# A decoder step with an RWKV-7 branch: VectorE makes the inverse's first operands before the other masked copies

## The chip, the cores and the metric

The kernel runs on one core of one Trainium2 chip. The metric is the time of one execution on the device in microseconds. The kernel before took 2723.53 us, the median of 3 runs (2720.12 to 2726.46).

## The reference

One decoder layer over 288 tokens: 256 prompt tokens and 32 sample tokens (8 sequences of 4). RMSNorm; one wide input projection (`w_in`); a recurrent branch A (causal convolution, gates, a scan); an RWKV-7 branch B with a matrix state; both projected, gated, merged and projected again; a squared-ReLU MLP; a gated per-layer embedding; a last RMSNorm. All in float32.

The change lies in branch B. For each head of 64 channels the reference steps through time:

```python
sa = jnp.einsum('bhij,bhj->bhi', S, -kk_t)
S = (S * w_t[:, :, None, :] + sa[..., None] * b_t[:, :, None, :]
     + v_t[..., None] * k_t[:, :, None, :])
y = jnp.einsum('bhij,bhj->bhi', S, r_t)
```

The kernel does this in chunks of 64 tokens. Within a chunk the step by step correction by `sa` becomes the inverse of a triangular 64x64 matrix (identity minus the strictly lower part of the pair products of `kk` and `b`, each with its decays), one for each head and chunk.

## The kernel before, in words

**Work and order.** The weights come in units of 128 columns (1 MB each). ScalarE makes a rounded high part `wh` of a unit, VectorE the rest `wl`, and TensorE does three products with each of the 16 blocks (`xh,wh`, `xl,wh`, `xh,wl`). The mixing part is a loop over 16 pairs of heads. A step `it` multiplies six units (k, r, v, the recurrent input, its gate, one merge gate) and is cut into 48 slots, eight to a unit. Behind each slot's part of a unit (6 matmuls), TensorE does the stages that the tables `LATE` (pair it - 1) and `EARLY` (pair it) name for that slot. ScalarE and VectorE walk through the same slots and tables in the same order, each in its own queue; between the engines stand only semaphores. So the order on each queue is written out by hand. The steps 2 to 15 are one hardware loop; the last step (`step(KT, "gb", True)`) has `LATE` alone and multiplies units of the other merge gate.

**The stages around the change.** Slot 0 of `LATE` transposes operands and forms `ar`, slot 2 the output gate and the bonus, slot 4 a part of branch A on VectorE. Slot 5 is `pairwise`. TensorE forms the pair products of a pair of heads: bank 4 and bank 5 (one for each head) get, for two groups of 128 tokens, four blocks of 64 columns; banks 2 and 3 get the transposed products, which ScalarE copies to `ab`. VectorE then does, in this order (lines 1337 and 1340 are its helpers `tt_` and `stt`, so that all such instructions carry these two lines; the trace shows `ams` and `am` as `both`, and `tt` and `tn` as `inv`):

1. two masked copies of all four blocks, bank 4 and 5 to `ams` (512 elements a partition each); they count `pair_read`;
2. `tn` = `ab` times the first level's mask;
3. `tt` = the first block of `ams` plus the identity;
4. `am[0]` = `ab` times the second level's mask (`level_masks(0, 1)`);
5. `tn` plus the identity, which counts `tn_ready[0]`;
6. `am[1..4]` (`level_masks(1, 5)`, 1024 elements a partition), which counts `am_ready`.

The inverse has five levels in two halves. `invert1a` (slot 9) multiplies `am[0]` with `tt`, 8 small products (64x64) to bank 5, and waits for `tn_ready[0]`; ScalarE copies the result to `yy`. `invert1b` (slot 10) multiplies `tn` with `yy` and `yy` with `tn`, to bank 5, and VectorE adds both to `inv`, which holds `tt` and `tn`. The levels 2 to 5 do the same at slots 12 to 26. The other blocks of `ams` are first read at slot 28 (`r0`). Bank 5 is next used by `u0` (slot 30), bank 6 by the gates at slot 0 and by `my0` (slot 31).

**What is queued behind them.** At slot 8 VectorE's queue has the token shift (`shift_mix`): three differences into `sd` and `zk`. At slot 9 `EARLY` has `wd`: TensorE multiplies `w2s`, ScalarE squares `zk` (line 1082), loads a table and takes the sigmoid `sigw` (line 1084). At slot 10 `EARLY` has `ad`: TensorE waits for that sigmoid before it writes the product with `a2s` to the same bank 7.

Of the kernel before, what the change touches and what calls it, by code (L numbers as in the profile page):

```python
# [24 lines left out]
ALU = mybir.AluOpType  # L25
ACT = mybir.ActivationFunctionType

P = 128
# [6 lines left out]
HEAD = 64  # L35
CHUNK = 64
# [69 lines left out]
U_PLE = U_FFN + 8 * KT  # L106


STEPS = {"dve_rg": 40, "dve_ch": 32}
ROW_LOADS = 27  # L110
N_INIT = 6
FFN_PLAN = (("up", 0), ("up", 1), ("down", 0), ("up", 2), ("down", 1), ("up", 3), ("down", 2), ("down", 3))
# [52 lines left out]
def program(nc, a):  # L165
    ctx = ExitStack()
    with ctx:
# [6 lines left out]
        bank = [ctx.enter_context(nc.psum_tensor(f"bank{k}", [P, 512], F32)) for k in range(8)]  # L174
# [438 lines left out]
        def _(pe):  # L613
# [99 lines left out]
            def stage(name, p, last):  # L713
# [49 lines left out]
                elif name[:6] == "invert":  # L763

                    l, part, count = int(name[6]), name[7], apart(one)
                    halves = [(q, bank[5], slice(c * CHUNK, (c + 1) * CHUNK)) for q in range(4) for c in range(2)]
                    if part == "a":
                        pe.wait_ge(tn_ready[l - 1], count)
                        if l == 2:
                            pe.wait_ge(am_ready, count)  # L770
                        for q, out, rc in halves:
                            done = mm(out[rc, q * CHUNK:(q + 1) * CHUNK], am[rc, l - 1, q, :], tt[rc, q, :], True, True)
                        done.then_inc(yy_mm, 1)
                    else:
                        pe.wait_ge(yy_read[l - 1], count)
                        for q, out, rc in halves:
                            done = mm(out[rc, q * CHUNK:(q + 1) * CHUNK], tn[rc, q, :], yy[rc, q, :], True, True)
                        if l < 5:
                            for q, out, rc in halves:
                                o = 256 + q * CHUNK  # L780
                                done = mm(out[rc, o:o + CHUNK], yy[rc, q, :], tn[rc, q, :], True, True)
                        done.then_inc(tn_mm, 1)
# [239 lines left out]
        def _(act):  # L1022
# [71 lines left out]
            def stage(name, p):  # L1094
# [9 lines left out]
                elif name == "gate":  # L1104
                    act.wait_ge(gout_mm, one)
                    act.activation(gout[:], bank[4][:, 0:NT], ACT.Copy).then_inc(gout_read, 1)
                elif name == "rg_decay":
                    act.wait_ge(th_ready, one)
                    act.activation(rgr[:], rgr[:], ACT.Exp, scale=dtc[:, NSP8:NSP8 + 1]).then_inc(rg_exp, 1)
                elif name == "rg_root":  # L1110
                    act.wait_ge(m2_ready, one)
                    act.activation(m2[:], m2[:], ACT.Sqrt).then_inc(m_root, 1)
                elif name == "turn":
                    act.wait_ge(turn_mm, one)
                    act.activation(tmb[:].rearrange("p a b -> p (a b)"), bank[2][:], ACT.Copy)
                    act.activation(tmv[:].rearrange("p a b -> p (a b)"), bank[3][:, 0:256], ACT.Copy)
                    turned = bank[3][:, 256:512].rearrange("p (a h j) -> p a h j", a=2, h=2)
                    for h in range(2):
                        ins = act.activation(skv[head_rows(h), :, :], turned[head_rows(h), :, h, :], ACT.Copy)
                    ins.then_inc(turn_read, 1)  # L1120
                elif name == "pairwise":
                    act.wait_ge(pair_mm, 3 * one)
                    for h in range(2):
                        act.activation(ab[:, 2 * h:2 * h + 2, :].rearrange("p a b -> p (a b)"), bank[2 + h][:, 0:2 * CHUNK], ACT.Copy).then_inc(ab_read, 1)
                elif name[:6] == "invert" and name[7] == "a":
                    act.wait_ge(yy_mm, 5 * p + int(name[6]))
                    act.activation(yy[:].rearrange("p a b -> p (a b)"), bank[5][:, 0:256], ACT.Copy).then_inc(yy_read[int(name[6]) - 1], 1)
                elif name == "state_in":
                    act.wait_ge(state_mm, one)
                    for b in range(2):  # L1130
                        act.activation(ms[:, 4 * b:4 * b + 4, :].rearrange("p a b -> p (a b)"), bank[2 + b][:], ACT.Copy).then_inc(state_read, 1)
                elif name == "samp_inv_a":
                    act.wait_ge(syy_mm, one)
                    act.activation(syy[:], bank[3][:, 0:SAMP], ACT.Copy).then_inc(syy_read, 1)
                elif name == "samp_r":
                    act.wait_ge(sr_mm, 2 * p + 1)
                    act.activation(sr[:], bank[3][:, 0:HEAD], ACT.Copy).then_inc(sr_read, 1)
                elif name == "samp_out":
                    act.wait_ge(sr_mm, 2 * one)
                    act.activation(yts[:], bank[3][:, 0:HEAD], ACT.Copy).then_inc(sr_read, 1)  # L1140
                    act.wait_ge(so_mm, 2 * p + 1)
                    act.activation(so[:].rearrange("p b j -> p (b j)"), bank[2][:], ACT.Copy).then_inc(so_ready, 1)
                    act.wait_ge(so_mm, 2 * one)
                    act.activation(yf[:, 0:SAMP], bank[3][:, HEAD:HEAD + SAMP], ACT.Copy)
                elif name[0] == "r" and name[1:].isdigit():
                    c = int(name[1:])
                    rc = slice((c % 2) * CHUNK, (c % 2 + 1) * CHUNK)
                    act.wait_ge(r_mm, NCH * p + c + 1)
                    act.activation(rs[rc, :], bank[4][rc, 0:P], ACT.Copy).then_inc(r_read[c], 1)  # L1149
                elif name == "fin":  # L1150
                    act.wait_ge(y_mm, NCH * one)
                    act.activation(yf[:, SAMP:], bank[7][:, SAMP:NT], ACT.Copy).then_inc(yf_ready, 1)
                    act.wait_ge(fin_mm, one)
                    act.activation(sfin[:], bank[2][:, 0:P], ACT.Copy).then_inc(fin_read, 1)
                elif name == "mean":
                    act.wait_ge(yc_ready, one)
                    act.activation(ysq[:], yc[:], ACT.Square).then_inc(ysq_ready, 1)
                elif name == "var":
                    act.wait_ge(var_ready, one)
                    act.activation(sd[:], sd[:], ACT.Sqrt).then_inc(y_root, 1)  # L1160
# [121 lines left out]
            n = 0  # L1282
# [47 lines left out]
        def _(dve):  # L1330
# [5 lines left out]
            def tt_(out, x, y, op):  # L1336
                return dve.tensor_tensor(out, x, y, op)  # L1337
# [201 lines left out]
            def level_masks(l0, l1):  # L1539

                n = l1 - l0
                masks = cst[:, C_LM + (l0 + 1) * CHUNK:C_LM + (l1 + 1) * CHUNK].rearrange("p (l t) -> p l t", l=n)
                return tt_(am[:, l0:l1], ab[:].unsqueeze(1).to_broadcast([P, n, 4, CHUNK]),
                           masks.unsqueeze(2).to_broadcast([P, n, 4, CHUNK]), ALU.mult)

            def stage(name, p, ch):
# [49 lines left out]
                        dve.wait_ge(xt_saved, 16)  # L1596
                    tt_(rga[:, bass.ds(p, 1), NB:].rearrange("p o t -> p (o t)"), th[:], gg[:], ALU.mult).then_inc(rga_ready, 1)
                elif name == "pairwise":
                    masks = cst[:, C_AM:C_AM + 256].unsqueeze(1).to_broadcast([P, 2, 256])
                    for h in range(2):  # L1600
                        dve.wait_ge(pair_mm, 3 * p + h + 1)
                        tt_(ams[:, 2 * h:2 * h + 2, :], bank[4 + h][:].rearrange("p (g t) -> p g t", g=2), masks, ALU.mult).then_inc(pair_read, 1)
                    dve.wait_ge(ab_read, 2 * one)
                    tt_(tn, ab[:], cst[:, C_LM:C_LM + CHUNK].unsqueeze(1).to_broadcast([P, 4, CHUNK]), ALU.mult).then_inc(ch.sem, ch.one())
                    eye = cst[:, C_ID2:C_ID2 + HEAD].unsqueeze(1).to_broadcast([P, 4, CHUNK])
                    dve.wait_ge(pair_read, 2 * one)
                    tt_(tt, ams[:, :, 0:CHUNK], eye, ALU.add).then_inc(ch.sem, ch.one())
                    if later:
                        dve.wait_ge(yy_mm, 5 * p)
                    level_masks(0, 1)  # L1610
                    dve.wait_ge(ch.sem, ch.so_far())
                    tt_(tn, tn, eye, ALU.add).then_inc(tn_ready[0], 1)
                    level_masks(1, 5).then_inc(am_ready, 1)
                elif name[:6] == "invert" and name[7] == "b":
                    l = int(name[6])
                    dve.wait_ge(tn_mm, 5 * p + l)
                    dve.wait_ge(tn_ready[l - 1], one)
                    n = 512 if l < 5 else 256
                    tt_(inv[:, 0:n], inv[:, 0:n], bank[5][:, 0:n], ALU.add).then_inc(tn_ready[l], 1)
                elif name == "samp_pair":  # L1620
                    dve.wait_ge(spair_mm, one)
                    tt_(sam[:].rearrange("p f t -> p (f t)"), bank[2][:, 0:4 * SAMP], cst[:, C_SAM:C_SAM + 128], ALU.mult).then_inc(ch.sem, ch.one())
# [283 lines left out]
```

## Time and profile before

| what | value |
|---|---|
| median of 3 runs | 2723.53 us |
| profiled execution, its own time | 2723.33 us |
| its span, first to last instruction | 2721.6 us |
| mean granted TensorE clock | 0.984 |
| TensorE busy | 2607.8 us (96%) |
| VectorE busy | 1606.1 us (59%) |
| ScalarE busy | 1128.6 us (41%) |
| GpSimd busy | 87.3 us (3%) |
| chain that ended last | PE 83%, DVE 10% |

PE is TensorE, DVE VectorE, ACT ScalarE, POOL GpSimd. L1337 is line 1337 of the kernel. A matmul's record lasts longer than the time it takes from the next one, since matmuls overlap; instructions of VectorE overlap by a little under 0.1 us. A releaser in brackets is what ended the idle time ahead of an instruction. The granted clock is a share of 2.4 GHz, so 0.50 is 1.2 GHz.

### The profile page before, as it was taken

To read this page: it belongs to the slowest core of one execution; us is meant where nothing else is said; L and a number is where in the kernel's file an instruction comes from. 1 tells how busy PE (TensorE), PEld (TensorE's weight loads), DVE (VectorE), ACT (ScalarE), POOL (GpSimd) and SP (SyncE) were. 2 spreads that over 40 slices of the span, in tenths; PEclk is the share of its full clock that TensorE was granted. 3 is DMA by queue.
4 is the path that set the end of the run, shared out by engine and by line. 5 is a ranking of instruction groups with operands and counts; after the bars stand their busy time and mean duration, and the time that the engine had idled before them with its cause. 6 is when DMAs were issued, how large, how long until landed. Compare 5 with 4: busy or idle time off the path is not lost.

```text
span 2721.6 us, 57790 instructions
## 1 busy us (share of the span) xinstructions
PE 2607.8 (96%) x23100; PEld 2440.5 (90%) x23100; DVE 1606.1 (59%) x2770; ACT 1128.6 (41%) x1514; POOL 87.3 (3%) x59
## 2 busy tenths in 40 slices
PE   5999999999999999999899999999999999999997
PEld 4988888888888888888799999999999999999996
DVE  5666776666667666666444556655444444445654
ACT  3544455444444545444343333444433333333323
POOL 0000000000000000000000000000000000000000
PEclk8999999999999999999999999999999999999998
DMA  5633333333333333334356766555665665665653
GB/s 153 160 99 90 97 97 91 93 91 102 99 88 85 100 91 96 96 93 105 85 154 189 218 188 168 166 162 164 169 169 156 169 168 157 170 168 159 174 141 96
DMA packets 699658, 361.60 MB, mean 133 GB/s; under 512 B 43905, under 2 KB 698531, under 8 KB 698659
## 3 DMA queue, kind: packets, MB, share of 16 engines
q1 hardware_dynamic: 699598, 360.76, 48.9%
q8 instruction: 43, 0.70, 0.1%
q14 instruction: 17, 0.14, 0.0%
HBM read 346.13 MB, written 14.59 MB: 133 GB/s over the span
## 4 chain that ended last, share of the span: by engine, by line
PE 83%; DVE 10%; issue 2%; ACT 2%; DMA 1%; DVEq 0%; SPq 0%; ACTq 0%
PE bank L615 82%; DVE wl L1669 2%; DVE sd L1657 1%; DVE both L1337 1%; PE bank L643 1%; DVE yc L1340 1%; DVE ysq L1337 1%; DMA raw<-w_in 1%; DVE inv L1337 0%; DVE nrm L1340 0%; DVE wl L1334 0%; ACT L1084 0%; DVE ar L1340 0%; DVE bv L1340 0%; DVE sd L1343 0%
## 5 line engine op out<-in xcount | busy, mean ns | idle before, releaser
L615 PE MATMUL bank<-xh,wh 128*128 128x288 f32 (+1 forms) x3136 | 1006.0, 321 | 16.2 <-DVE xl L1337 8.9
L615 PE MATMUL bank<-xl,wh 128*128 128x288 f32 (+1 forms) x3136 | 934.8, 298 | 0.0
L615 PE MATMUL bank<-xh,wl 128*128 128x288 f32 (+1 forms) x3136 | 934.2, 298 | 0.0
L615 PEld LDWEIGHTS bank<-xh,wh 128*128 128x128 f32 x3136 | 596.2, 190 | 51.4 <-issue 8.1
L1334 DVE TENSOR_TENSOR wl<-raw,wh 128x2048 fp32r<-128x2048 f32 x206 | 472.1, 2292 | 232.7 <-ACT wh L1028 232.7
L615 PEld LDWEIGHTS bank<-xl,wh 128*128 128x128 f32 x3136 | 597.3, 190 | 7.4
L615 PEld LDWEIGHTS bank<-xh,wl 128*128 128x128 f32 x3136 | 596.7, 190 | 0.0
L615 PE MATMUL bank<-sbh,wl 128*128 128x288 f32 x1792 | 532.6, 297 | 0.0
L615 PE MATMUL bank<-sbh,wh 128*128 128x288 f32 x1792 | 529.8, 296 | 1.9 <-DVE wl L1334 1.9
L615 PE MATMUL bank<-sbl,wh 128*128 128x288 f32 x1792 | 530.3, 296 | 0.0
L1028 ACT ACTIVATE wh<-raw 128x2048 fp32r<-128x2048 f32 x206 | 392.6, 1906 | 285.1 <-PE bank L615 276.5
L615 PEld LDWEIGHTS bank<-sbh,wh 128*128 128x128 f32 x1792 | 338.7, 189 | 2.1 <-issue 2.1
L615 PEld LDWEIGHTS bank<-sbl,wh 128*128 128x128 f32 x1792 | 337.6, 188 | 0.0
L615 PEld LDWEIGHTS bank<-sbh,wl 128*128 128x128 f32 x1792 | 336.8, 188 | 0.0
L1669 DVE TENSOR_TENSOR wl<-raw,wh 128x1024 fp32r<-128x1024 f32 x204 | 265.4, 1336 | 5.2 <-ACT wh L1194 4.2
L1194 ACT ACTIVATE wh<-raw 128x1024 fp32r<-128x1024 f32 x204 | 212.5, 1051 | 44.4 <-PE bank L615 44.0
L1337 DVE TENSOR_TENSOR rga<-rga,bank 128x288 f32 (+1 forms) x80 | 36.4, 455 | 145.0 <-PE bank L615 145.0
L1289 ACT ACTIVATE tmp<-tmp 128x288 f32<-128x288 f32 x64 | 28.5, 445 | 225.3 <-DVE tmp L1340 225.3
L1636 DVE COPY us<-bank 64x128 f32<-64x128 f32 x64 | 18.5, 288 | 159.7 <-PE bank L615 159.7
L1337 DVE TENSOR_TENSOR inv<-inv,bank 128x512 f32<-128x512 f32 (+1 forms) x80 | 50.7, 634 | 101.3 <-PE bank L615 101.2
L1149 ACT ACTIVATE rs<-bank 64x128 f32<-64x128 f32 x64 | 17.3, 270 | 170.8 <-PE bank L615 170.8
L615 PE MATMUL bank<-inv,both 64*64 64x64 f32 x1280 | 55.3, 226 | 31.6 <-DVE inv L1337 31.6
(276 smaller groups left out, 2523.7 us busy)
## 6 DMA issues: line engine op xcount, KB each, us to landing
raw<-w_in SPq DMA_DIRECT2D x116, 1024.0 KB, 5.8
raw<-w_up SPq DMA_DIRECT2D x64, 1024.0 KB, 6.3
raw<-w_down SPq DMA_DIRECT2D x64, 1024.0 KB, 5.8
raw<-w_rg_o SPq DMA_DIRECT2D x16, 1024.0 KB, 6.0
raw<-w_rw_o SPq DMA_DIRECT2D x16, 1024.0 KB, 5.9
raw<-w_o SPq DMA_DIRECT2D x16, 1024.0 KB, 5.8
raw<-w_ple_gate SPq DMA_DIRECT2D x16, 1024.0 KB, 6.0
s<-state_rwkv SPq DMA_DIRECT2D x32, 128.0 KB, 3.9
```

What stands on the lines that cost most here:

```text
L615: return pe.matmul(out, lhsT, rhs, start=start, stop=stop, skip_group_check=True)
L643: return pe.transpose(out, in_, ident)
L1028: act.activation(wh[slot][:], raw[slot][:], ACT.Copy).then_inc(hi_done, 1)
L1149: act.activation(rs[rc, :], bank[4][rc, 0:P], ACT.Copy).then_inc(r_read[c], 1)
L1194: act.activation(wh[slot][:, k, :], raw[slot][:, k, :], ACT.Copy).then_inc((half_done, hi_done)[part], 1)
L1289: act.activation(tmp[u][:], tmp[u][:], ACT.Square).then_inc(h_sq, 1)
L1334: dve.tensor_tensor(wl[slot][:], raw[slot][:], wh[slot][:].bitcast(F32), ALU.subtract).then_inc(lo_done, 1)
L1337: return dve.tensor_tensor(out, x, y, op)
L1340: return dve.scalar_tensor_tensor(out, x, s, y, op0, op1)
L1636: dve.tensor_copy(us[rc, :], bank[5][rc, 0:P]).then_inc(u_read, 1)
L1657: dve.reciprocal(sd[:], sd[:]).then_inc(ch.sem, ch.one())
L1669: ins = dve.tensor_tensor(wl[slot][:, k, :], raw[slot][:, k, :], wh[slot][:, k, :].bitcast(F32), ALU.subtract)
```

## The change: what it does

The stage `pairwise` of VectorE does its work in another order and in other pieces: the first block of each bank is masked straight into `tt` (two products of 128 elements a partition), the identity is added in place, then comes `level_masks(0, 1)`, which now counts `tn_ready[0]`. Only then come the two instructions for `tn`; the second counts `pair_read`, once a step. Then the masked copies of the remaining three blocks (384 elements a partition each), then `level_masks(1, 5)`. Four more counts of the step's own semaphore go with it. `invert1a` waits as before for `tn_ready[0]`, which no longer includes `tn`; therefore `invert1b` also waits for `pair_read`, on TensorE and on VectorE. All products of the inverse go to bank 6 instead of bank 5, which the masked copies may still be reading.

```diff
--- before.py
+++ after.py
@@ -106,7 +106,7 @@
 U_PLE = U_FFN + 8 * KT
 
 
-STEPS = {"dve_rg": 40, "dve_ch": 32}
+STEPS = {"dve_rg": 40, "dve_ch": 36}
 ROW_LOADS = 27
 N_INIT = 6
 FFN_PLAN = (("up", 0), ("up", 1), ("down", 0), ("up", 2), ("down", 1), ("up", 3), ("down", 2), ("down", 3))
@@ -763,7 +763,7 @@
                 elif name[:6] == "invert":
 
                     l, part, count = int(name[6]), name[7], apart(one)
-                    halves = [(q, bank[5], slice(c * CHUNK, (c + 1) * CHUNK)) for q in range(4) for c in range(2)]
+                    halves = [(q, bank[6], slice(c * CHUNK, (c + 1) * CHUNK)) for q in range(4) for c in range(2)]
                     if part == "a":
                         pe.wait_ge(tn_ready[l - 1], count)
                         if l == 2:
@@ -773,6 +773,8 @@
                         done.then_inc(yy_mm, 1)
                     else:
                         pe.wait_ge(yy_read[l - 1], count)
+                        if l == 1:
+                            pe.wait_ge(pair_read, count)
                         for q, out, rc in halves:
                             done = mm(out[rc, q * CHUNK:(q + 1) * CHUNK], tn[rc, q, :], yy[rc, q, :], True, True)
                         if l < 5:
@@ -1124,7 +1126,7 @@
                         act.activation(ab[:, 2 * h:2 * h + 2, :].rearrange("p a b -> p (a b)"), bank[2 + h][:, 0:2 * CHUNK], ACT.Copy).then_inc(ab_read, 1)
                 elif name[:6] == "invert" and name[7] == "a":
                     act.wait_ge(yy_mm, 5 * p + int(name[6]))
-                    act.activation(yy[:].rearrange("p a b -> p (a b)"), bank[5][:, 0:256], ACT.Copy).then_inc(yy_read[int(name[6]) - 1], 1)
+                    act.activation(yy[:].rearrange("p a b -> p (a b)"), bank[6][:, 0:256], ACT.Copy).then_inc(yy_read[int(name[6]) - 1], 1)
                 elif name == "state_in":
                     act.wait_ge(state_mm, one)
                     for b in range(2):
@@ -1596,27 +1598,33 @@
                         dve.wait_ge(xt_saved, 16)
                     tt_(rga[:, bass.ds(p, 1), NB:].rearrange("p o t -> p (o t)"), th[:], gg[:], ALU.mult).then_inc(rga_ready, 1)
                 elif name == "pairwise":
-                    masks = cst[:, C_AM:C_AM + 256].unsqueeze(1).to_broadcast([P, 2, 256])
+                    pairs = [bank[4 + h][:].rearrange("p (g t) -> p g t", g=2) for h in range(2)]
+                    eye = cst[:, C_ID2:C_ID2 + HEAD].unsqueeze(1).to_broadcast([P, 4, CHUNK])
+                    first = cst[:, C_AM:C_AM + CHUNK].unsqueeze(1).to_broadcast([P, 2, CHUNK])
                     for h in range(2):
                         dve.wait_ge(pair_mm, 3 * p + h + 1)
-                        tt_(ams[:, 2 * h:2 * h + 2, :], bank[4 + h][:].rearrange("p (g t) -> p g t", g=2), masks, ALU.mult).then_inc(pair_read, 1)
+                        tt_(tt[:, 2 * h:2 * h + 2, :], pairs[h][:, :, 0:CHUNK], first, ALU.mult).then_inc(ch.sem, ch.one())
+                    dve.wait_ge(ch.sem, ch.so_far())
+                    tt_(tt, tt, eye, ALU.add).then_inc(ch.sem, ch.one())
                     dve.wait_ge(ab_read, 2 * one)
-                    tt_(tn, ab[:], cst[:, C_LM:C_LM + CHUNK].unsqueeze(1).to_broadcast([P, 4, CHUNK]), ALU.mult).then_inc(ch.sem, ch.one())
-                    eye = cst[:, C_ID2:C_ID2 + HEAD].unsqueeze(1).to_broadcast([P, 4, CHUNK])
-                    dve.wait_ge(pair_read, 2 * one)
-                    tt_(tt, ams[:, :, 0:CHUNK], eye, ALU.add).then_inc(ch.sem, ch.one())
                     if later:
                         dve.wait_ge(yy_mm, 5 * p)
-                    level_masks(0, 1)
+                    level_masks(0, 1).then_inc(tn_ready[0], 1)
+                    tt_(tn, ab[:], cst[:, C_LM:C_LM + CHUNK].unsqueeze(1).to_broadcast([P, 4, CHUNK]), ALU.mult).then_inc(ch.sem, ch.one())
                     dve.wait_ge(ch.sem, ch.so_far())
-                    tt_(tn, tn, eye, ALU.add).then_inc(tn_ready[0], 1)
+                    tt_(tn, tn, eye, ALU.add).then_inc(pair_read, 1)
+                    masks = cst[:, C_AM + CHUNK:C_AM + 256].unsqueeze(1).to_broadcast([P, 2, 192])
+                    for h in range(2):
+                        tt_(ams[:, 2 * h:2 * h + 2, CHUNK:256], pairs[h][:, :, CHUNK:256], masks, ALU.mult).then_inc(ch.sem, ch.one())
                     level_masks(1, 5).then_inc(am_ready, 1)
                 elif name[:6] == "invert" and name[7] == "b":
                     l = int(name[6])
                     dve.wait_ge(tn_mm, 5 * p + l)
                     dve.wait_ge(tn_ready[l - 1], one)
+                    if l == 1:
+                        dve.wait_ge(pair_read, one)
                     n = 512 if l < 5 else 256
-                    tt_(inv[:, 0:n], inv[:, 0:n], bank[5][:, 0:n], ALU.add).then_inc(tn_ready[l], 1)
+                    tt_(inv[:, 0:n], inv[:, 0:n], bank[6][:, 0:n], ALU.add).then_inc(tn_ready[l], 1)
                 elif name == "samp_pair":
                     dve.wait_ge(spair_mm, one)
                     tt_(sam[:].rearrange("p f t -> p (f t)"), bank[2][:, 0:4 * SAMP], cst[:, C_SAM:C_SAM + 128], ALU.mult).then_inc(ch.sem, ch.one())
```

## Rows read from the trace of the kernel before

**Rows 1.** The page: busy time by engine.
```profile
PE 2607.8 (96%) x23100; PEld 2440.5 (90%) x23100; DVE 1606.1 (59%) x2770; ACT 1128.6 (41%) x1514; POOL 87.3 (3%) x59
```

**Rows 2.** Waits of TensorE: us in total, times, longest.
```profile
PE bank L615 <- DVE inv L1337: 31.6, 15, 2.1
```

**Rows 3.** Tile `low`: idle time of its users' engine until a releaser (us, times).
```profile
  ACT sigw L1084: 16.6, 15
```

**Rows 4.** Timeline of TensorE, one step: start us, us, what, count, idle before.
```profile
758.94 0.68 PE L615 MATMUL bank<-inv,both 64*64 64x64 f32 x16 [2.11 <-DVE inv L1337]
...
763.42 0.75 PE L615 MATMUL bank<-low,a2s 96*128 96x288 f32 x2 [1.22 <-ACT sigw L1084]
```

**Rows 5.** Timeline of VectorE, the same step.
```profile
756.18 1.28 DVE L1337 TENSOR_TENSOR both<-bank,cst 128x512 f32<-128x512 f32 x2
757.38 0.41 DVE L1337 TENSOR_TENSOR inv<-ab,cst 128x256 f32<-128x256 f32 x1
...
758.38 0.42 DVE L1337 TENSOR_TENSOR inv<-inv,cst 128x256 f32<-128x256 f32 x1
758.71 1.22 DVE L1337 TENSOR_TENSOR both<-ab,cst 128x1024 f32<-128x1024 f32 x1
759.85 0.18 DVE L1337 TENSOR_TENSOR sd<-ex 128x32 f32<-128x32 f32 x1
...
760.01 0.42 DVE L1337 TENSOR_TENSOR sd<-ex 128x255 f32<-128x255 f32 x1
760.46 0.52 DVE L1340 SCALAR_TENSOR_TENSOR zk<-sd,ptu,ex 128x288 f32<-128x288 f32 x1
```

**Rows 6.** Timeline of ScalarE, the same step.
```profile
761.02 0.54 ACT L1082 ACTIVATE ksq<-zk,ptu 128x288 f32<-128x288 f32 x1 [0.97 <-DVE zk L1340]
761.57 1.28 ACT L1084 ACT_TABLE_LOAD   x1
762.86 0.50 ACT L1084 ACTIVATE sigw<-bank,ptu 128x288 f32<-128x288 f32 x1
```

**Rows 7.** Chain of waits through the step before it: start us, us, what.
```profile
682.60 0.53 DVE zk L1340
...
685.00 0.51 ACT sigw L1084
```

**Rows 8.** Stretches behind waits of TensorE: busy us by engine, PEclk, DMA share, GB/s.
```profile
212.83:217.83 5.00, 3.78 (x59) 3.25 (x59) 3.62 (x9) 3.27 (x5) 0.00 (x0) 1.00 0.16 40
...
446.74:451.74 5.00, 5.00 (x57) 4.28 (x58) 2.16 (x6) 3.28 (x5) 0.00 (x0) 0.66 0.17 42
...
836.83:841.83 5.00, 5.00 (x46) 4.31 (x48) 2.00 (x5) 3.28 (x5) 0.00 (x0) 0.50 0.16 38
...
1305.71:1310.71 5.00, 1.70 (x24) 1.40 (x24) 1.08 (x1) 3.00 (x5) 0.00 (x0) 0.70 0.25 69
...
1326.91:1331.91 5.00, 5.00 (x50) 4.93 (x50) 2.96 (x3) 0.89 (x1) 0.00 (x0) 0.66 0.00 0
```

**Rows 9.** Timeline of VectorE in other steps.
```profile
425.63 0.29 DVE L1337 TENSOR_TENSOR mtmp<-mp,bank 128x128 f32<-128x128 f32 x1
...
443.98 1.28 DVE L1337 TENSOR_TENSOR both<-bank,cst 128x512 f32<-128x512 f32 x2
...
834.06 1.28 DVE L1337 TENSOR_TENSOR both<-bank,cst 128x512 f32<-128x512 f32 x2
...
913.59 1.28 DVE L1337 TENSOR_TENSOR both<-bank,cst 128x512 f32<-128x512 f32 x2
```

**Rows 10.** Timeline of TensorE, a step with a slow clock, and the last step.
```profile
451.47 0.75 PE L615 MATMUL bank<-low,a2s 96*128 96x288 f32 x2
...
1310.68 1.12 PE L615 MATMUL bank<-yy,inv 64*64 64x64 f32 x16 [3.30 <-ACT yy L1127]
...
1326.91 0.68 PE L615 MATMUL bank<-yy,inv 64*64 64x64 f32 x16 [2.50 <-ACT yy L1127]
```

**Rows 11.** Timeline of ScalarE in the last step.
```profile
1309.00 0.41 ACT L1186 ACTIVATE gat<-bank 128x288 f32<-128x288 f32 x1
```

## The prediction
> **What bounds the kernel now.** I read the busy shares first: TensorE is busy for 96% of the span, VectorE for 59% [rows 1]. So a change of VectorE's work can only act through places where TensorE waits. The waits of TensorE come next [rows 2]: the largest is "bank <- DVE inv", 31.6 us in 15 waits of 2.1 us. It is the first product of the inverse (invert1a, slot 9), which waits for the last operand that VectorE makes in the stage "pairwise". The change aims at this wait.
>
> A second place matters as much. Of the sigmoid of the decay (ScalarE, `sigw`, line 1084) the view by tile says that TensorE sat idle until it for 16.6 us in 15 waits [rows 3]: this is the product with `a2s` (slot 10), one slot behind the inverse. In the step that begins at 756 us the timeline of TensorE shows both: 2.11 us idle up to 758.94, then 1.22 us idle up to 763.42, with invert1a, the `w2s` product, one unit part and invert1b between them [rows 4]. The timelines of VectorE and ScalarE say where the second wait comes from [rows 5, 6]: behind "pairwise" VectorE's queue holds the token shift that makes `zk`, which ends at 760.46 + 0.52 = 760.98; ScalarE squares `zk` at 761.02 (0.54), loads a table (1.28), takes the sigmoid at 762.86 (0.50), ended 763.36, and the `a2s` product starts at 763.42. The chain of waits through a like step goes the same way: the masked copies, `inv`, the 1024-wide level masks, `sd`, `zk`, the table load, `sigw`, and only then TensorE [rows 7] (two pieces of it). The product invert1a is not on it. From the first masked copy to the `a2s` product this takes 763.42 - 756.18 = 7.24 us, and it takes 7.24 in 8 of the 15 steps that have this product. In the other 7 TensorE itself was late, for the reason that comes now.
>
> The third thing is TensorE's clock. After 9 of the 15 inverse waits the mean granted clock of the next 5 us is between 0.50 and 0.70, after 6 it is 1.00 [rows 8] (its first four lines, of 15): for a while TensorE runs at the 1.2 GHz level in place of 2.4. Today most of that is hidden: the slow stretch lies between the two waits, and eats the second one. In one such step the `a2s` product starts at 451.47, 7.49 behind the first masked copy of 443.98 [rows 9, 10] (six steps lose 0.21 to 0.26 so, 1.42 together). Only the step of 834 us pays in full: its masked copies start at 834.06 and the next step's at 913.59, 79.53 us apart [rows 9], against 834.06 - 756.18 = 77.88 in the step before, 1.65 more. All slow stretches behind the inverse wait thus cost 1.42 + 1.65 = 3.1 us.
>
> **The change, part by part.** Durations and starts give what one VectorE instruction occupies in its queue: 0.60 us for 512 elements a partition (two from 756.18 to 757.38), 0.33 for 256 (758.38 to 758.71), 1.14 for 1024 (to 759.85) [rows 5]. A 128-wide one lasts 0.29 [rows 9]; less the 0.09 by which these overlap (0.42 against 0.33), 0.20. For 384 wide I take 0.47, between 0.33 and 0.60. Where the next instruction waits for this one's result, it starts 0.03 behind its end (760.01 + 0.42, then 760.46) [rows 5].
>
> *Before*, from the first masked copy: 2 x 0.60, then 4 x 0.33, the fourth being the last operand, then 1.14: the shift begins 759.85 - 756.18 = 3.67 us on. invert1a starts at 2.76.
>
> *After*: first product 0.20, second 0.32 (waited for), identity added 0.33, and the level mask starts at 0.85 and ends at 0.85 + 0.42 = 1.27. With the 0.14 that TensorE takes from end to start today (758.38 + 0.42 to 758.94), invert1a can start at 1.41: 1.35 us earlier. Its wait falls from 2.11 to 0.76 us. Then 0.33 for the level mask, 0.45 for the product with the `tn` mask (now waited for at once), 0.33 for its identity, 2 x 0.47 for the rest of the masked copies, 1.14: 4.04 us. The elements are the same 3072 a partition before and after; what is added are two instructions' fixed parts (0.13) and two exposed waits (2 x 0.12). The stage gets 0.37 us longer, and everything behind it is 0.37 us later: `zk`, the square, the table, the sigmoid, `a2s`. Bounds: it cannot get shorter, since the elements stay and instructions are added, so 0.13 is the low end; 0.6 is the high end, if the strided PSUM reads of 64 columns are paid like the 256-wide form (2 x 0.13 more).
>
> The row with the waited successor is where a rule can be weighed. The Trainium skill (VectorE: DVE Perf Modes, "The DRAIN you can't avoid") says that on chained VectorE instructions the semaphore costs nothing extra. By that rule the stage grows by 0.13 a step, and the end comes 3.6 us earlier than I say below. The trace differs: 0.44 to 0.45 between starts where the next one waits (255 wide), 0.33 where none does (256 wide) [rows 5].
>
> So TensorE reaches invert1a as now, waits 0.76 in place of 2.11, does the same 3.26 us of work, and waits at `a2s` for 1.22 + 1.35 + 0.37 = 2.94 us. **The wait moves by one slot and grows.** All 15 steps with the product pay 0.37: +5.6 us. In the last step (no `a2s`) the 1.35 gained is worth nothing: invert1b waits there 3.30 us for ScalarE's `yy`, which stands behind a gate eviction that ends at 1309.41 [rows 10, 11] and does not depend on the inverse.
>
> *The clock.* A wait of 0.76 should leave it alone: no step shows a fall that a 1.22 us wait alone brought. But 14 steps (all but the first, whose wait is 0.41 + 0.37) now have one wait of 2.94. Of the 2.1 us waits 9 of 15 were followed by the low level; the two longer ones of the last step (3.30 and 2.50) both were, the second shown [rows 8, 10]. I take 12 of 14. What one costs: it now falls behind `a2s`, where no later wait hides it. Uncovered it costs the 1.65 of the step of 834; where the fall begins while TensorE still waits, part of it is free. I take two thirds, 1.1: +13.2 us. Bounds: 0 (none falls, or all in idle time) and 14 x 1.65 = 23. The 3.1 us of today go.
>
> *The rest costs nothing.* The other bank: `bank[6]` was last read by the gate sigmoid, for which TensorE already waits at slot 5, and is next written in slot 31; `bank[5]` next in slot 30. The added wait of invert1b on TensorE (for `tn`) is over at 2.1 us behind the first copy, invert1b comes at 3.5; behind it on TensorE stands only the `a2s` product, which waits anyway. The copies for slot 28 and the level masks for slot 12 have 10 us and more. VectorE's own wait in invert1b is for something it did long before. invert1b's result comes earlier for VectorE, so `kp` and the half splits of the weights gain slack.
>
> Sum, against the profiled execution's 2723.3 us: + 5.6 + 13.2 - 3.1 = + 15.7, **2739 us**. The median of the timed runs, 2723.5, is the same within 0.2.
>
> **The rivals.**
> (a) *The wait moves, the clock does not punish it.* As the forecast, but few slow stretches cost anything: 2723.3 - 3.1 + 5.6 = 2726, up to 2729 with three of them. For: six of the 15 waits were harmless. Against: 2.94 is longer than all of those.
> (b) *Gain at the inverse that is kept.* Place: the `a2s` product. If the sigmoid chain had slack of 1.35 us (if ScalarE got `zk` otherwise than behind "pairwise"), 15 x 1.35 = 20 us would go, 2703. It decides at 1.22 us: as soon as the chain to the sigmoid is not the later one, the gain is real. Against: ScalarE stood idle 0.97 us for `zk`, and TensorE for `sigw`, in the very rows [rows 4, 6].
> (c) *The low level feeds itself.* Slow stretches that begin inside the wait are followed by a second one, as in the step of 834, where the clock stays at 0.50 for 5 us [rows 8]. With 14 x 1.65 and a second stretch in six steps: 2723.3 - 3.1 + 5.6 + 33 = 2759.
>
> **How the numbers follow.** Forecast 0.63; (a) 0.18; (b) 0.06; (c) 0.08; 0.05 for a mix near no change (a stage that grows by 0.13 only, and no slow stretches: 2722). A measurement here tells 0.2%, 5.4 us, from no change, so slower means above 2729. (a) is half within it. Faster 0.07, same 0.13, slower 0.80. The range, 2726 to 2756, holds the forecast with its bounds and most of (a), and leaves out (b) and the worst of (c).
>
> **What would show it.** TensorE's wait for `inv` falls from 31.6 us to about 11 (15 x 0.76); its wait for `sigw` grows from 16.6 to about 42 (14 x 2.94 and 0.8). Counted from VectorE's first product of the stage: the token shift at 4.04, `a2s` at 7.6 us in every step. Low granted clock behind `a2s`, in some 12 steps, and step lengths of 78.3 without it and near 79.5 with it. The forecast is wrong if `a2s` comes earlier than 7.24 us behind the stage's start, or if steps with a wait of 2.9 us keep the clock at 1.00.

## The result, and the profile after

The changed kernel takes 2745.21 us (median of 4 runs, 2742.2 to 2747.0) against 2723.4 us; the ratio is 1.008, with a 95% interval of 1.0065 to 1.0095. It is slower by 22 us, where 16 were forecast. The profiled execution took 2747.0 us, its span is 2745.2.

The busy shares hardly move; TensorE works nearly as long as before and waits longer. First the page's busy line, then the waits of TensorE (us in total, times, longest), which answer to [rows 1] and [rows 2].

```profile
PE 2614.2 (95%) x23100; PEld 2445.9 (89%) x23100; DVE 1611.9 (59%) x2802; ACT 1129.1 (41%) x1514; POOL 87.3 (3%) x59
```
```profile
PE bank L615 <- ACT sigw L1086: 41.9, 15, 2.9
PE bank L615 <- DVE both L1339: 11.6, 15, 0.8
```

The wait at the inverse (now for the level mask in `both`) fell from 31.6 to 11.6 us; the wait for the sigmoid is now 41.9. The timeline of TensorE through one step, answering to [rows 4]:

```profile
694.03 0.68 PE L615 MATMUL bank<-inv,both 64*64 64x64 f32 x16 [0.76 <-DVE both L1339]
...
700.23 1.33 PE L615 MATMUL bank<-low,a2s 96*128 96x288 f32 x2 [2.94 <-ACT sigw L1086]
```

VectorE in the same step, answering to [rows 5], and ScalarE, answering to [rows 6]:

```profile
692.62 0.48 DVE L1339 TENSOR_TENSOR inv<-bank,cst 128x128 f32<-128x128 f32 x2
693.13 0.42 DVE L1339 TENSOR_TENSOR inv<-inv,cst 128x256 f32<-128x256 f32 x1
693.47 0.42 DVE L1339 TENSOR_TENSOR both<-ab,cst 128x256 f32<-128x256 f32 x1
693.81 0.42 DVE L1339 TENSOR_TENSOR inv<-ab,cst 128x256 f32<-128x256 f32 x1
694.26 0.42 DVE L1339 TENSOR_TENSOR inv<-inv,cst 128x256 f32<-128x256 f32 x1
694.60 1.01 DVE L1339 TENSOR_TENSOR both<-bank,cst 128x384 f32<-128x384 f32 x2
695.53 1.21 DVE L1339 TENSOR_TENSOR both<-ab,cst 128x1024 f32<-128x1024 f32 x1
696.67 0.18 DVE L1339 TENSOR_TENSOR sd<-ex 128x32 f32<-128x32 f32 x1
...
697.28 0.52 DVE L1342 SCALAR_TENSOR_TENSOR zk<-sd,ptu,ex 128x288 f32<-128x288 f32 x1
```
```profile
697.83 0.53 ACT L1084 ACTIVATE ksq<-zk,ptu 128x288 f32<-128x288 f32 x1 [2.69 <-DVE zk L1342]
...
699.68 0.50 ACT L1086 ACTIVATE sigw<-bank,ptu 128x288 f32<-128x288 f32 x1
```

The level mask, on which invert1a now waits, is ready 1.27 us behind the stage's start (693.47 + 0.42 - 692.62), and invert1a starts at 1.41. The token shift starts at 696.67 - 692.62 = 4.05 us where it was 3.67, and `a2s` at 7.61 where it was 7.24. In all 15 steps with an `a2s` product it starts 7.61 to 7.63 us behind the stage's start.

The clock makes the rest. Three steps of the changed kernel, then 3 us stretches around the wait of a long one (`a2s` at 700.23) and of a middle one (at 781.15). Columns: length, busy us of PE, PEld, DVE, ACT, POOL, granted clock, DMA share, GB/s.

```profile
614.30:692.60 78.30, 73.77 (x796) 64.28 (x795) 53.74 (x124) 37.14 (x62) 5.33 (x3) 1.00 0.36 94
692.60:773.50 80.90, 76.38 (x795) 66.64 (x795) 53.76 (x124) 37.24 (x62) 5.33 (x3) 0.96 0.35 91
773.50:853.30 79.80, 75.25 (x795) 65.56 (x795) 53.81 (x124) 37.25 (x62) 5.33 (x3) 0.98 0.36 93
...
696.00:699.00 3.00, 1.30 (x34) 1.01 (x32) 2.88 (x9) 1.15 (x2) 0.00 (x0) 1.00 0.04 9
699.00:702.00 3.00, 1.77 (x5) 1.48 (x6) 2.60 (x12) 2.52 (x4) 0.00 (x0) 0.51 0.00 0
702.00:705.00 3.00, 3.00 (x15) 2.98 (x14) 2.85 (x5) 0.32 (x2) 0.00 (x0) 0.50 0.00 0
705.00:708.00 3.00, 3.00 (x30) 2.67 (x29) 0.27 (x1) 2.05 (x4) 0.00 (x0) 0.85 0.40 102
...
778.00:781.00 3.00, 0.21 (x8) 0.07 (x4) 2.81 (x9) 2.22 (x4) 0.00 (x0) 1.00 0.00 0
781.00:784.00 3.00, 2.85 (x10) 2.54 (x11) 2.51 (x12) 1.55 (x3) 0.00 (x0) 0.50 0.00 0
784.00:787.00 3.00, 3.00 (x34) 2.76 (x33) 2.19 (x2) 1.47 (x3) 0.00 (x0) 0.93 0.00 0
```

There are three kinds of step. Of the 14 with the 2.94 us wait, 3 keep the clock and take 78.3 us. In 6 the 1.2 GHz level begins about where the wait ends (781.00 to 784.00) and costs 1.5 to 1.6 us. In 5 it begins further inside the wait (699.00 to 702.00) and goes on for twice as long: 2.6 to 2.9 us each. I call the slow stretch of the 6 single and that of the 5 double.

### The profile page after: what moved, and what is told of

The parts are those of the page before. It is cut to its first block, busy times and chain, and to the rows that moved or that the text cites. A ratio compares the mean times of both kernels' runs of the same rounds, so it can differ in the third digit from the quotient of the medians.

```text
span 2745.2 us, 57867 instructions
## 1 busy us (share of the span) xinstructions
PE 2614.2 (95%) x23100; PEld 2445.9 (89%) x23100; DVE 1611.9 (59%) x2802; ACT 1129.1 (41%) x1514; POOL 87.3 (3%) x59
## 4 chain that ended last, share of the span: by engine, by line
PE 81%; DVE 10%; issue 3%; ACT 2%; DMA 2%; DVEq 0%; SPq 0%; ACTq 0%
PE bank L615 80%; DVE wl L1677 2%; PE bank L643 1%; DVE sd L1665 1%; DVE yc L1342 1%; DVE both L1339 1%; ACT L1086 1%; DVE ysq L1339 1%; DMA raw<-w_in 1%; DVE inv L1339 1%; DMA gb_scratch<-gat 0%; DVE sd L1339 0%; DVE nrm L1342 0%; DVE sd L1345 0%; DVE ar L1342 0%
## 5 line engine op out<-in xcount | busy, mean ns | idle before, releaser
L1339 DVE TENSOR_TENSOR sbl<-tmp,sbh 128x288 f32 (+1 forms) x64 | 29.3, 458 | 77.1 <-ACT sbh L1293 77.1
```

## The experiments

Every kernel's time is beside that of the kernel before on the same chip.

| kernel | median us (range, runs) | before there | ratio, 95% interval |
|---|---|---|---|
| e1, bank alone | 2722.57 (2719.83 to 2728.63, 10) | 2722.7 | 0.9985 to 1.0008 |
| e2, changed, a2s at slot 12 | 2682.51 (2681.13 to 2684.19, 4) | 2722.7 | 0.9832 to 0.987 |
| e3, before, a2s at slot 12 | 2720.48 (2714.84 to 2723.99, 10) | 2722.93 | 0.9978 to 0.9997 |
| e4, changed, rest at slot 9 | 2698.84 (2696.81 to 2700.75, 4) | 2722.7 | 0.9893 to 0.9931 |
| e5, changed, 20 products in the wait | 2727.7 (2724.43 to 2728.8, 10) | 2722.7 | 1.0007 to 1.0026 |
| e6, e2 and e4 together | 2682.48 (2679.65 to 2684.11, 4) | 2721.74 | 0.9839 to 0.9872 |
| e7, e2 with the inverse a slot later | 2781.19 (2777.27 to 2781.39, 4) | 2722.93 | 1.0188 to 1.0224 |
| e8, changed, 8 products in the wait | 2729.62 (2726.89 to 2735.07, 10) | 2722.93 | 1.0015 to 1.0034 |
| e9, changed, a copy between | 2749.42 (1) | 2722.93 | single run |
| e10, e2 with w2s first | 2679.64 (2677.14 to 2680.43, 4) | 2721.74 | 0.9828 to 0.9861 |

### e1: the bank alone

```diff
 # on the kernel before, at its three places
-halves = [(q, bank[5], ...
+halves = [(q, bank[6], ...
```


> The kernel before with one part of the change alone: the inverse's products go to bank 6 instead of bank 5. Theory (the wait moved from the inverse to the a2s product, the slow clock behind it): the bank plays no part, 2723 us within 3, the waits of TensorE for `inv` 31.6 us and for `sigw` as before. Rival (the other bank disturbs the gates or the chunk updates, and part of the 22 us comes from there): slower than before by several us, up to 2745.

The ratio is 0.9997; TensorE's wait for `inv` is 31.6 us in 15 waits, as before. Of the 14 steps with the wait of 2.11 us the clock fell behind it in 10, where it fell in 8 of the kernel before; in the steps that kept the clock the wait for `sigw` is 1.22 us, as before. The bank plays no part.

### e4: the rest of the stage behind the token shift

```diff
-    9: ["invert1a"],
+    9: ["invert1a", "pair_rest"],
...
+                elif name == "pair_rest":
+                    pairs = [bank[4 + h][:]...
                     masks = cst[:, C_AM + CHUNK:C_AM + 256]...
                     for h in range(2):
                         tt_(ams[:, 2 * h:2 * h + 2, CHUNK:256], ...
                     level_masks(1, 5).then_inc(am_ready, 1)
```


> The changed kernel with VectorE's rest of the stage (masked copies of the three other blocks, level masks 1 to 4) moved from slot 5 to slot 9, behind the token shift. Theory: zk and the sigmoid come 0.47 + 0.47 + 1.14 = 2.08 us earlier, a2s at 7.62 - 2.08 = 5.54 us behind the stage's start; TensorE waits 0.77 at the inverse and 0.86 at a2s, no slow clock behind either; a step of 77.88 - 1.70 = 76.2 us; 2723.4 - 3.1 - 15 x 1.70 = 2695 us. Rival (the order of operands, the bank, or the earlier inverse costs the time, not what stands ahead of zk): stays near 2745. Rival (the VectorE work only moves the wait again, to the inverse's second level or to the half splits at slots 11 and 12): 2720 or more, with a new wait of TensorE in the list.

2698.84 us, 24 less than before and 46 less than the changed kernel: the same instructions on every engine, three of them at another place of one queue. The timeline of TensorE, and one step:

```profile
668.88 0.68 PE L615 MATMUL bank<-inv,both 64*64 64x64 f32 x16 [0.78 <-DVE both L1339]
...
673.02 0.75 PE L615 MATMUL bank<-low,a2s 96*128 96x288 f32 x2 [0.87 <-ACT sigw L1086]
```
```profile
667.40:743.60 76.20, 73.74 (x796) 64.25 (x794) 53.62 (x124) 37.14 (x62) 5.33 (x3) 1.00 0.38 97
```

The step is 76.2 us as worked out, with two short waits, and no step of the loop has a slow clock. (The median is 4 us above the 2695 I gave; the profiled execution took 2696.8.) So the order of the operands was never the harm. What harmed is what stood ahead of `zk`. No later wait of the loop grew by it; in the last step the wait for `yy` is 5.2 us, where the changed kernel has 4.45.

### e5 and e8: products nobody reads, in the wait

```diff
                 elif name == "ad":
+                    if not (isinstance(it, int) and it < 2):
+                        for _ in range(20):          # 8 in e8
+                            mm(bank[3][:, 0:NT], wh[1][:, 0, :], xh[:, 0, NB:NX], True, True)
                     pe.wait_ge(sig_ready, 2 * it + 1)
```


> The changed kernel; ahead of the wait for the sigmoid (a2s, slot 10, from the third step on) TensorE does 20 products of 128x288 whose result nobody reads (some 2.6 us). It adds work in the wait and takes nothing away. Theory (the slow clock behind the 2.94 us wait costs about 23 us in the changed kernel: 6 steps with one stretch of 1.5 and 5 with two of 2.7): no low clock in the loop, all steps near 78.3 us, 2745 - 23 = 2722 us. Rival (the steps of 79.8 and 80.9 us are long for another reason and the clock only follows): 2745 or more.

> The changed kernel with 8 unread products (about 1.0 us) ahead of the wait for the sigmoid instead of 20, so that some 1.9 us of idle time are left of the 2.94. Theory (the longer the wait, the more steps fall to the slow clock, and nothing hides it): between the two, about 9 of 14 steps with one slow stretch of 1.5 us and hardly a second one: 2727.7 + 14 = 2741 us. Rival (a wait under 2 us does no harm): 2728 us as with 20 products. Rival (any wait costs as the full one): 2745 us.

With 20 products more a step, TensorE's timeline has the wait filled, and two steps in a row are 78.2 us at full clock:

```profile
684.90 2.93 PE L615 MATMUL bank<-xh,wh 128*128 128x288 f32 x20
687.91 0.75 PE L615 MATMUL bank<-low,a2s 96*128 96x288 f32 x2
```
```profile
602.00:680.20 78.20, 76.53 (x815) 66.88 (x814) 53.65 (x124) 37.12 (x62) 5.33 (x3) 1.00 0.37 94
680.30:758.50 78.20, 76.52 (x815) 66.87 (x814) 53.63 (x124) 37.12 (x62) 5.33 (x3) 1.00 0.36 94
```

`a2s` still starts 7.62 us behind the stage's start; only the clock changed. From the start of the first stage `pairwise` on VectorE to that of the last one this kernel takes 1172.57 us, the changed one 1195.47, the one before 1170.33. So the clock costs 22.9 us of the changed kernel, and the longer chain is the other 2.2 net; the rival, 2745 or more, is out. More work made the kernel 17.5 us faster. The total of 2727.7 is above the 2722 I gave. I subtracted 23 from the whole time of the changed kernel; its profiled execution spent 3.8 us less than the one before behind the start of the last stage, with fewer slow stretches there, and 5.2 us less than that of e5. That is not of the loop: in the twelve profiled executions this part takes between 1414.5 and 1421.5 us.

With 8 products a wait of 1.67 us is left (24.2 us in 15 waits, the first 0.8), and 3 of 14 steps take 79.9 us instead of 78.3, none 80.9. A step of each kind:

```profile
761.90:840.10 78.20, 74.94 (x803) 65.28 (x802) 53.65 (x124) 37.13 (x62) 5.33 (x3) 1.00 0.37 94
918.40:998.30 79.90, 76.65 (x803) 66.79 (x802) 53.81 (x125) 37.22 (x62) 5.33 (x3) 0.98 0.36 92
```

That is between the theory's 9 and the rival's none; 2729.6 lies nearer to the rival. The profiled execution, at 2734.0, was the second slowest of the ten, so the others probably had no more falls. The expectation of "9 of 14" is a miss. In the profiled executions the clock fell behind 3 of 14 waits of 1.67 us, behind 8, 10 and 10 of 14 waits of 2.11 (before, e1, e3), 11 of 14 of 2.81 (e9) and 11 of 14 of 2.94. So the share rises between 1.67 and 2.11 us; whether it still grows above that, these counts do not tell. (The ninth fall that the prediction counted, in the last step, began 2.0 us behind the wait at the inverse and 0.3 us into the later wait of 3.30, so it may belong to that one.)

### e2 and e3: a2s two slots later, in the changed kernel and in the one before

```diff
-    10: ["ad"],
-    13: ["kk_sum"],
+    12: ["ad"],
+    14: ["kk_sum"],
```


> The changed kernel with the a2s product moved from slot 10 to slot 12 and the kk sum behind it from 13 to 14. Theory: two unit parts, the state transposes and the first half of the second level (3.3 us of TensorE) cover the 2.94 us wait; left is 0.77 us at the inverse, no slow clock, a step of 77.88 - 1.34 - 1.22 = 75.3 us, 2723.4 - 3.1 - 15 x 2.56 = 2682 us. Rival (TensorE is needed early by what follows a2s, and the wait moves on to the kk sum or to the half splits): 2700 or more, with that wait in the list.

> The kernel before with the a2s product moved from slot 10 to slot 12 and the kk sum from 13 to 14, nothing else: the fourth corner beside before, changed, and changed with a2s at slot 12. Theory: the 1.22 us wait for the sigmoid goes, the 2.11 us wait for `inv` stays, and the slow clock behind it is no longer hidden by a wait at a2s; a step without it 77.88 - 1.22 = 76.66 us, some 9 of 15 steps lose 1.5 more: 2723.4 - 3.1 - 18.3 + 13.5 = 2715 us. The change would then be worth 33 us less time with a2s at slot 12, where it cost 22 with a2s at slot 10. Rival (the slow clock behind the inverse wait costs nothing even uncovered): 2702.

The four corners: before 2723, changed 2745; with `a2s` at slot 12, 2720 and 2683 (2682 was worked out). One and the same change costs 22 us or saves 38. In e2 a step takes 75.2 us, in e3 one of two lengths. The first row is a step of e2, the other two are of e3:

```profile
586.30:661.50 75.20, 73.60 (x795) 64.17 (x794) 53.37 (x124) 36.68 (x62) 5.33 (x3) 1.00 0.38 98
```
```profile
443.80:520.40 76.60, 73.67 (x796) 64.25 (x795) 53.30 (x122) 36.99 (x62) 5.33 (x3) 1.00 0.37 96
520.40:598.50 78.10, 75.19 (x795) 65.46 (x795) 53.30 (x123) 37.11 (x62) 5.33 (x3) 0.98 0.37 95
```

In e3 the wait of 1.22 us is gone, and the time is only 2 us less. In the profiled execution 10 of the 14 steps with the 2.11 us wait took the slow clock behind it, now with no wait behind that to hide it, at 1.5 us each: 18 saved, 15 given back. The 3.1 us that slow stretches cost before went too, and from the first stage's start to the last one's this profiled execution is 6.8 us shorter (1163.49 against 1170.33). The rival, 2702, is out. My 2715 is below the median of 2720; the profiled execution, at 2714.8, was the fastest of the ten. Its mean granted clock is 0.985, that of the nine others 0.981 to 0.984, so they lay longer at the low level; in which steps is not known.

### e9: what a waited successor costs

```diff
-                    dve.wait_ge(ch.sem, ch.so_far())
-                    tt_(tn, tn, eye, ALU.add).then_inc(pair_read, 1)
+                    tn_made = ch.so_far()
...
                         tt_(ams[:, 2 * h:2 * h + 2, CHUNK:256], ...
+                        if h == 0:
+                            dve.wait_ge(ch.sem, tn_made)
+                            tt_(tn, tn, eye, ALU.add).then_inc(pair_read, 1)
```


> The changed kernel; on VectorE the first masked copy of the rest (384 wide) stands between the product that makes tn and the addition that reads it, so that the addition's wait is over when it comes. Theory (a waited successor costs 0.12 us more than one that is not): the stage up to the token shift takes 3.93 us instead of 4.05 and a2s comes at 7.50. Rival (the semaphore costs nothing on chained instructions, as the Trainium skill has it in VectorE: DVE Perf Modes, The DRAIN you can't avoid): 4.05 and 7.62 as before the edit. The total may move by 2 us either way with the slow clock, no reading of it is meant.

```profile
692.27 0.48 DVE L1339 TENSOR_TENSOR inv<-bank,cst 128x128 f32<-128x128 f32 x2
...
693.46 0.42 DVE L1339 TENSOR_TENSOR inv<-ab,cst 128x256 f32<-128x256 f32 x1
693.80 0.55 DVE L1339 TENSOR_TENSOR both<-bank,cst 128x384 f32<-128x384 f32 x1
694.26 0.42 DVE L1339 TENSOR_TENSOR inv<-inv,cst 128x256 f32<-128x256 f32 x1
...
696.19 0.18 DVE L1339 TENSOR_TENSOR sd<-ex 128x32 f32<-128x32 f32 x1
```

The shift starts at 3.92 us, not 4.05: the `tn` product occupies 0.34 us where its reader is not next, 0.45 in the changed kernel. The Trainium skill (VectorE: DVE Perf Modes, "The DRAIN you can't avoid") says, from a row of `tensor_copy` instructions, that the semaphore costs nothing extra. For the products and sums here the measurement differs, and it decides: a wait for the result of the instruction just ahead, 256 elements wide, costs 0.11 us (0.45 against 0.34), and the stage is 0.13 us shorter without it. The time, of a single run, says nothing; its falls of the clock came in partly other steps.

### e7: the inverse one slot later, a miss

```diff
-    9: ["invert1a"],
-    10: ["invert1b", "rg_scan"],
-    11: ["state_in"],
+    10: ["invert1a", "rg_scan"],
+    11: ["invert1b", "state_in"],
```


> The changed kernel with a2s at slot 12, kk sum at 14, and the inverse's first level one slot later (invert1a at 10, invert1b at 11, ahead of the state transposes). Theory: one unit part (0.83 us) covers the 0.77 us wait; no wait of TensorE for VectorE left in this stretch, a step of 75.24 - 0.77 = 74.5 us, 2682.5 - 15 x 0.77 = 2671 us. Rival (the inverse's levels follow each other too closely then: the second level at slot 12 waits for VectorE's addition, which stands behind a half split and the scan): 2682 or more, a new wait for `inv` at slot 12.

2781 us, slower by 2%, and neither theory had the place. TensorE and ScalarE in one step:

```profile
793.27 0.68 PE L614 MATMUL bank<-inv,both 64*64 64x64 f32 x16
800.27 1.12 PE L614 MATMUL bank<-yy,inv 64*64 64x64 f32 x16 [5.29 <-issue]
```
```profile
796.60 0.54 ACT L1083 ACTIVATE ksq<-zk,ptu 128x288 f32<-128x288 f32 x1 [3.40 <-DVE zk L1341]
797.15 1.28 ACT L1085 ACT_TABLE_LOAD   x1
798.45 0.50 ACT L1085 ACTIVATE sigw<-bank,ptu 128x288 f32<-128x288 f32 x1
798.85 1.05 ACT L1195 ACTIVATE wh<-raw 128x1024 fp32r<-128x1024 f32 x1
799.80 0.37 ACT L1128 ACTIVATE yy<-bank 128x256 f32<-128x256 f32 x1
```

The product of invert1a was done by 794, but ScalarE's queue now has the square, the table, the sigmoid and half a unit's high part ahead of `yy`, all behind the same `zk`. The wait of 0.77 us became one of 5.29. That is 4.5 us of the 6.7 by which a step is longer than in e2 (81.9 against 75.2). The other 2.2 us go with the clock, which fell in every step, with a double slow stretch. The view names "issue" as the releaser; the queue of ScalarE shows the cause. The step:

```profile
791.40:873.30 81.90, 75.78 (x795) 66.29 (x794) 53.83 (x124) 37.07 (x62) 5.33 (x3) 0.96 0.35 90
```

### e10 and e6: the best version

```diff
 # on e2, TensorE's walk through the slots
+                    if units == "loop" and slot == 9:
+                        early("wd", it)
                     if chain:
                         for name in LATE.get(slot, []):
                             stage(name, it - 1, units != "loop")
-                    if units == "loop":
+                    if units == "loop" and slot != 9:
```


> The changed kernel with a2s at slot 12, kk sum at 14, and on TensorE alone the w2s product of slot 9 ahead of invert1a instead of behind it; ScalarE and VectorE keep their order. Theory: the product (0.37 us) fills half of the 0.77 us wait at the inverse, 0.40 are left, a step of 75.24 - 0.37 = 74.9 us, 2682.5 - 15 x 0.37 = 2677 us. Rival (as with the inverse at slot 10, something that stands ahead of ScalarE's yy moves the wait on): 2682 or more, and a wait for `yy` in the list.

> Both remedies together: the changed kernel with a2s at slot 12, kk sum at 14, and VectorE's rest of the stage at slot 9. Theory (each only takes away the wait at a2s, and that is gone with either): no more than a2s at slot 12 alone, 2682 us within 3, steps of 75.2. Rival (the VectorE queue ahead of zk still sets something else): 2675 or less.

e10 leaves the queues of ScalarE and VectorE alone. The `w2s` product fills part of the wait, 0.28 us are left in a step of TensorE's timeline:

```profile
661.70 0.65 PE L615 MATMUL bank<-low,w2s 96*128 96x288 f32 x2
662.63 0.68 PE L615 MATMUL bank<-inv,both 64*64 64x64 f32 x16 [0.28 <-DVE both L1341]
```

A step takes 74.92 us against 75.24 in e2 and e6, and `a2s` starts 7.62 us behind the stage's start, after some 0.1 us of idle time: the chain to its sigmoid has no slack left. The 2679.64 us are 0.9844 of the kernel before, 42 us below it, and the fastest version here. Its runs overlap those of e6 at the edge, but from the first stage's start to the last one's its profiled execution is 4.4 us shorter (1125.30 against 1129.71). e6 has the time of e2: each remedy takes away the same wait, and it can go only once.

## Why the prediction was right, and where its sum was off

**The wait at the inverse, 2.11 to 0.76 us: right.** Measured 0.76 to 0.79 in 15 steps, 11.6 us where I had 11.

**The stage 0.37 us longer, and `a2s` with it: right.** 4.05 and 7.62 us were measured, 4.04 and 7.61 forecast. The rule by which it would have grown by 0.13 is refuted by e9 as far as its waits go.

**The wait moves to `a2s` and grows to 2.94: right.** 41.9 us against 42. Rival (b), the gain that is kept, is out for this kernel, and e2 and e4 show that its deciding point was the right one: as soon as the chain to the sigmoid is not the later one, the gain is real.

**The last step gains nothing: right.** invert1b waits there 4.45 us for `yy` instead of 3.30 [rows 10]:

```profile
1338.12 1.12 PE L615 MATMUL bank<-yy,inv 64*64 64x64 f32 x16 [4.45 <-ACT yy L1129]
```

**The bank and the added waits cost nothing: right for the bank by e1.** The added waits were not tried alone; in the changed kernel the loop's time is used up by the other terms.

**The clock, 12 falls at 1.1 us: the term that was mis-sized.** 11 of 14 steps fell, near the 12. But they cost 22.9 us, not 13.2, which is 2.1 each. The price had two faults. The 1.65 us of the step of 834 was not that of one uncovered stretch: the slow stretch there is a double one, and it also took in the 1.22 us wait at `a2s`.

```profile
836.70:843.40 6.70, 6.57 (x59) 5.64 (x59) 2.85 (x8) 3.64 (x5) 0.00 (x0) 0.50 0.14 34
```

Together that is 1.65 + 1.22 = 2.87, what a double stretch costs in the changed kernel; a single one costs 1.5 to 1.6. And my two thirds rested on the idea that a stretch that begins inside the wait is partly free. It was the other way about: the 6 single stretches began about where the wait ends and cost 1.5 to 1.6 in full, and the 5 that began inside the wait were followed by a second one and cost 2.6 to 2.9. That is the mechanism of rival (c), in 5 steps, and I had given it 0.08 as a case of its own instead of a share in the sum. With the measured size the sum is 5.6 + 22.9 - 3.1 = 25.4, and from the first stage's start to the last one's the two profiles differ by 1195.47 - 1170.33 = 25.1. (The 3.1 left out a seventh step with a small loss, the one that begins at 1225.53, so it is nearer to 3.4.) The profiled executions differ by less in total, 23.7: up to the first stage's start the changed kernel took 2.4 us more, behind the last one's 3.8 less. So it is in part luck that the forecast lies only 6 us from the measured time; between the first stage's start and the last one's it is 9.4 short (15.7 against 25.1). Rival (a), that the clock does not punish the longer wait, is refuted by e5. My last sign of being wrong, steps that keep the clock behind a wait of 2.9 us, was put too strictly: 3 of 14 kept it, and the forecast itself had 2.

Whether a slow stretch is single or double goes with where it begins. In the changed kernel the 5 double ones began 0.5 to 1.2 us ahead of the wait's end, the 6 single ones from 0.2 us ahead of it to 0.8 behind. In e9 5 double ones began 0.4 to 1.0 ahead, 6 single ones 0.1 to 0.9 behind, and in e7 15 steps of 15 had a double one, begun 0.5 to 2.0 ahead. Close to the wait's end it goes either way: 0.18 us ahead and double in the step of 834 before, 0.15 ahead and single in the step of e1 that begins at 757.12. Why is not settled.

## What to carry to other kernels

An operand made earlier for one engine does nothing for what stands behind it in the queue of the engine that makes it, and each added instruction and wait there delays it (here by 0.37 us). So before moving work, follow each queue to the next instruction for which the bound engine waits, here a product of TensorE that waits for a sigmoid of ScalarE, behind a token shift in VectorE's queue. Work that no one needs yet belongs behind the instruction that someone does need (e4), and a consumer whose operand is late belongs one or two slots later (e2). A wait of TensorE costs more than its length where the clock falls behind it and no second wait hides the slow stretch; the two short waits of e4 (0.77 and 0.87 us) never brought a fall, one of 1.67 did in some steps.

## What the runs showed of the hardware that I had not expected

- 20 unread products in a wait of 2.94 us made the kernel 17.5 us faster (2745.2 to 2727.7). Between the first stage's start and the last one's they saved 22.9 us, by the clock alone.
- The fall of the clock is not a matter of yes or no at some length of wait: it came with 3 of 14 waits of 1.67 us (e8), 28 of 42 of 2.11 (before, e1, e3), 22 of 28 of 2.81 and 2.94 (e9, changed), in otherwise equal steps.
- Slow stretches came single (1.5 to 1.6 us lost) or double (2.6 to 2.9), and the double ones were those that began before the wait was over: of the stretches that began 0.4 us or more ahead of its end, in all steps but the last of the changed kernel, e9 and e7, 25 of 25 were double.
